# Projections: the second tile's rotary queries are turned in the next group, and every later turn moves by one product

### Which function is being tuned?

```python
h_l = rmsnorm(x_lat, norm1_g[i]) * (1 + sc1_l) + sh1_l
q = (rmsnorm(h @ w_dq, g_q) @ w_uq).reshape(B, L, MLA_HEADS, MLA_NOPE + MLA_ROPE)
q_nope, q_rope = q[..., :MLA_NOPE], q[..., MLA_NOPE:]
kv_a = h @ w_dkv
c_kv = rmsnorm(kv_a[..., :MLA_KV_RANK], g_kv)
k_rope = kv_a[..., None, MLA_KV_RANK:]
q_rope = apply_rope(q_rope, ang)
k_rope = apply_rope(k_rope, ang)
```

### What was edited?

TensorE turns the first tile's rotary queries of the group before at the end of a pass as it did, and those of the second tile in the next pass, after the first query product. The turns of the query latents move behind the first KV product, those of the KV latents behind the second query product, and the first half of the turns of x behind the second KV product. ScalarE and VectorE take the banks in the same new order. In VectorE's queue the second tile's subtractions stand behind the normalisation of x and the first four gate columns.

```diff
+        def older(g):
+            return not (isinstance(g, int) and g < 2)
...
 ScalarE, group:
                     prep()
                     q_stats(g, 0)
+                if older(g):
+                    qr_fills(fill(g - 1, T_QR), g - 2, 1)
+                kv_stats(g, 0)
                 if old:
                     q_fills(fill(g, T_CQ), g - 1)
-                kv_stats(g, 0)
+                if latent:
+                    q_stats(g, 1)
                 if old:
                     kv_fills(fill(g, T_CKV), g - 1)
                 if latent:
-                    q_stats(g, 1)
                     h_fills(fill(g, T_X), c_next, 0, par)
                 kv_stats(g, 1)
...
                     q_copy(g - 1, 1)
-                    qr_fills(fill(g, T_QR), g - 1)
+                    qr_fills(fill(g, T_QR), g - 1, 0)
...
 VectorE, group:
                     prep(n)
                     gate_columns(g, 0, 4)
+                if older(g):
+                    qr_fills(fill(g - 1, T_QR), g - 2, 1)
+                if latent:
+                    gate_columns(g, 4, DC)
                 if old:
                     q_fills(fill(g, T_CQ), g - 1)
                 if latent:
                     q_normed(n + 1, 0)
-                    gate_columns(g, 4, DC)
...
                     rotate_queries(g - 1, 1)
-                    qr_fills(fill(g, T_QR), g - 1)
+                    qr_fills(fill(g, T_QR), g - 1, 0)
...
 TensorE, group:
                 if latent:
                     q_down(g, 0, par)
+                if older(g):
+                    transpose_qr(g - 2, fill(g - 1, T_QR), 1)
+                kv_down(g, 0, par)
                 if old:
                     transpose_q(g - 1, fill(g, T_CQ))
-                kv_down(g, 0, par)
+                if latent:
+                    q_down(g, 1, par)
                 if old:
                     transpose_kv(g - 1, fill(g, T_CKV))
+                kv_down(g, 1, par)
                 if latent:
-                    q_down(g, 1, par)
                     pe.wait_ge(xn_ready, TG * g + 2 * TG)
                     transpose_x(fill(g, T_X), 0)
-                kv_down(g, 1, par)
-                if latent:
                     pe.wait_ge(acc_ready, g + 1)
...
                     q_up(g - 1, 1)
-                    transpose_qr(g - 1, fill(g, T_QR))
+                    transpose_qr(g - 1, fill(g, T_QR), 0)
```

More of the change, by code:

```diff
@@ L370, in q_copy, with qr_fills @@
                                scale=1 / WS).then_inc(q_raw_ready, 1)
[L372 to L377, removed]
+            def qr_fills(n0, g, j):
+                for u in range(2):
+                    act.wait_ge(t_full, n0 + 2 * j + u + 1)
+                    act.activation(qrT[:, 4 * u:4 * u + 4, ds(g * G + j * P, P)],
+                                   tb[u][:, :].rearrange("p (h t) -> p h t", h=4), ACT.Copy).then_inc(t_copied, 1)
             mod_rows_copy(0)
@@ L432, in _ @@
             group(NGL, 1)
+            qr_fills(fill(NGL, T_QR), NGL - 1, 1)
             kv_fills(CTX_FILL, NGL)
@@ L544, in rotate_queries, with qr_fills @@
                 rotate(q_raw[:, :, :], cs, sn, q_rot[:, j, :, 0:ROPE], q_rot[:, j, :, ROPE:2 * ROPE], HEADS, q_rot_ready)
[L546 to L552, removed]
+            def qr_fills(n0, g, j):
+                for u in range(2):
+                    dve.wait_ge(t_copied, n0 + 2 * j + u + 1)
+                    lo = qrT[ROPE:P, 4 * u:4 * u + 4, ds(g * G + j * P, P)]
+                    dve.tensor_tensor(lo, tb[u][ROPE:P, :].rearrange("p (h t) -> p h t", h=4), lo,
+                                      ALU.subtract).then_inc(t_free, 1)
             ROOTS = 1 + 2 * TG
@@ L674, in q_up, with transpose_qr @@
                 ins.then_inc(qr_full, 1)
[L676 to L683, removed]
+            def transpose_qr(g, n0, j):
+                pe.wait_ge(q_rot_ready, TG * g + j + 2)
+                for u in range(2):
+                    pe.wait_ge(t_free, n0 + 2 * j + u - 1)
+                    for v in range(4):
+                        ins = pe.transpose(tb[u][:, v * P:(v + 1) * P], q_rot[:, j, 4 * u + v, :], ident[:, :])
+                    ins.then_inc(t_full, 1)
             def group(g, par):
@@ L728, in _ @@
             group(NGL, 0)
+            transpose_qr(NGL - 1, fill(NGL, T_QR), 1)
             transpose_kv(NGL, CTX_FILL)
```

### Where does the old version spend its time?

One profiled execution on the slowest core, in us unless ns is written; L12 is line 12 of the kernel. 1 busy time (PEld: TensorE's weight loads), 2 busy tenths in 40 slices (PEclk: granted clock), 3 DMA queues, 4 the chain that ended last, 5 costly groups with the idle time before them and its releaser, 6 DMA issues. The chain is left out here.

```text
span 2737.7 us, 56277 instructions
## 1 busy us (share of the span) xinstructions
PE 2463.8 (90%) x18693; PEld 1463.4 (53%) x18694; DVE 1638.0 (60%) x2879; ACT 1466.5 (54%) x2197; POOL 1126.7 (41%) x737
## 2 busy tenths in 40 slices
PE   6888879999999999999999969986599999999991
PEld 2455546666566666666665645553355555555550
DVE  3566645454555545455554535556689787886873
ACT  3566545565564655566564623232567566655653
POOL 0000026355453545455353520022366666665661
PEclk9999999999999999999999989997799999999996
DMA  7222128587684858678484883342999999998977
GB/s 267 93 93 92 46 58 164 110 156 149 117 153 94 170 99 160 128 141 159 96 161 94 163 221 120 127 139 93 318 337 355 321 307 293 336 344 263 316 213 272
DMA packets 767096, 502.17 MB, mean 183 GB/s; under 512 B 622483, under 2 KB 640571, under 8 KB 766993
## 3 DMA queue, kind: packets, MB, share of 16 engines
q1 hardware_dynamic: 742544, 458.17, 61.5%
q0 software_dynamic: 24496, 43.30, 7.3%
HBM read 303.82 MB, written 56.74 MB: 132 GB/s over the span
## 5 line engine op out<-in xcount | busy, mean ns | idle before, releaser
L874 POOL TENSOR_TENSOR attend_split<-attend_prob,attend_split 128x1024 f16<-128x1024 f32 (+1 forms) x256 | 601.6, 2371 | 600.3 <-ACT attend_split L932 600.3
L925 ACT ACTIVATE attend_prob<-attend_s_ps,attend_neg_max 128x1024 f32<-128x1024 f32 (+1 forms) x384 | 343.2, 897 | 410.2 <-DVE attend_neg_max L1025 410.2
L1019 DVE TENSOR_REDUCE attend_mx<-attend_s_ps 128x1 f32<-128x512 f32 (+1 forms) x640 | 393.1, 635 | 127.8 <-PE attend_s_ps L1140 113.2
L1152 PE MATMUL attend_o_ps<-attend_v,attend_pT 128*128 128x256 f16 x2304 | 399.0, 274 | 23.7 <-DMA attend_pT<-attend_split 20.2
L1154 PE MATMUL attend_o_ps<-attend_v,attend_pT 128*128 128x128 f16 x2304 | 391.5, 220 | 0.0
L932 ACT ACTIVATE attend_split<-attend_prob 128x1024 f16<-128x1024 f32 (+1 forms) x256 | 297.2, 1161 | 4.1
L2166 PE MATMUL experts_gu_ps<-gate_up_hi,experts_xThi 128*64 128x512 f16 x1280 | 252.4, 384 | 13.7 <-DVE gate_up_lo L1846 11.7
L1152 PEld LDWEIGHTS attend_o_ps<-attend_v,attend_pT 128*128 128x128 f16 x2304 | 226.7, 98 | 55.9 <-DMA attend_pT<-attend_split 18.9
L2166 PE MATMUL experts_gu_ps<-gate_up_lo,experts_xThi 128*64 128x512 f16 x1280 | 251.2, 381 | 0.0
L2166 PE MATMUL experts_gu_ps<-gate_up_hi,experts_xTlo 128*64 128x512 f16 x1280 | 251.2, 381 | 0.0
L1997 POOL DMA_INDIRECT x<-experts_y_out,experts_target x80 | 197.0, 2463 | 131.3 <-DVE experts_y_out L2104 112.1
(11 more groups left out here) (284 smaller groups left out, 4725.3 us busy)
## 6 DMA issues: line engine op xcount, KB each, us to landing
shared<-in_w_up SPq DMA_DIRECT2D x64, 1024.0 KB, 10.0
down_raw<-in_w_down SPq DMA_DIRECT2D x64, 1024.0 KB, 10.8
shared<-in_w_gate SPq DMA_DIRECT2D x32, 1024.0 KB, 7.9
gate_raw<-in_w_gate SPq DMA_DIRECT2D x32, 1024.0 KB, 9.6
shared<-in_mod_w SPq DMA_DIRECT2D x8, 2048.0 KB, 8.1
project_x_t<-in_xc SPq DMA_DIRECT2D x9, 1024.0 KB, 8.6
attn<-attend_o_out SPq DMA_DIRECT2D x128, 64.0 KB, 1.6
gate_up_hi<-attn SPq DMA_DIRECT2D x16, 512.0 KB, 3.9
```

Source lines behind the costliest of these rows:

```text
L874: pool.tensor_tensor(split[part][par][:, 1, :], prob[:, cols[part][0]:cols[part][1]], split[part][par][:, 0, :], ALU.subtract).then_inc(lo ...
L925: act.activation(prob[:, k0:k1], row[:, k0:k1], ACT.Exp, bias=neg_max[:, 1:2], scale=SOFTMAX_SCALE, accum_out=rsum[:, n:n + 1]).then_inc(s ...
L1019: step.did(dve.tensor_reduce(mx[:, c:c + 1], s_ps[:, c, 0:SB[c][1]], AX.X, ALU.max))
L1152: pe.matmul(o_ps[:, 0:2 * VD], pT[part][par][:, j, :], v[:, key, :, :].rearrange("p a n -> p (a n)"), start=(key == 0), stop=False)
```

### How long did it take before?

| | |
|---|---|
| time before, median of 3 runs | 2745.47 us (2743.97 to 2751.61) |
| the profiled execution, its own time | 2739.33 us |
| its span | 2737.7 us |
| TensorE busy over the span | 90% |
| VectorE, ScalarE busy over the span | 60%, 54% |
| a fetch of x (1024 KB), issue to landing | 8.6 us |
| ScalarE, squares and root of a group's x, 191.34 to 193.99 us | 2.65 us |
| TensorE waits for `qrT` L551 at the rotary turns (L682) | 21.9 us, 8 times |

### What did the forecast say?

TensorE was taken to set the pace in the projections: a pass of about 32.8 us instead of 34.3, seven such passes giving some 10 us, everything behind unchanged. Forecast 2735 us, range 2721 to 2745 us.

### Faster or slower?

The edit cost 0.71% of the run time.

The changed kernel takes 2763.14 us (median of 10 runs, 2754.91 to 2774.85), the kernel before 2743.53 us (10 runs, 2736.54 to 2751.61). The ratio is 1.0071, with a 95% interval of 1.0056 to 1.0086: slower by about 19.6 us.

The account below looks back on a forecast made before the run.

Parts of the forecast that it names:

- the old wait: TensorE's stop at each pass's end before the second tile's rotary turns: claimed to disappear, about 2.7 us a pass.
- little is won there: At the last pass of the projections: little gain claimed, since no new query product follows; seven passes give some 10 us.
- a wait of TensorE for the banks: At the query-latent turns: most of the removed wait claimed to come back, as 1.2 to 1.7 us.
- The five terms: TensorE's path from x's last turn to the query-latent turns: 2.6, 2.4, 5.2, 1.0, 3.3, given as about 15.3 us.
- VectorE's 17 us: From x's last turn until both banks are free: fetch 8.6, squares 2.7, normalising 1.6, columns 2.85, subtractions 1.3 us.
- the next x lands 8.6 us later: First term of VectorE's path: the next x claimed to land 8.6 us after the last turn of x ends.
- the forecast pass of 32.8 us: One projection pass of the changed kernel: claimed about 32.8 us instead of 34.3.
- about 1 us of slow products: In each projection pass: perhaps 1 us claimed saved on products at a lower rate, beside the 2.7 us wait.
- The rival with late bank releases and later turns of x: In the projections: each costs TensorE 2 us or more, pass grows about 1.3 us, 2755 us; slower by over 0.3%: 0.05.
- Its second half: The rival's claim that the later turns of x cost TensorE a wait of 2 us or more.

### Why was the prediction wrong?

The main cause of the slower time: each pass of the changed kernel fetches x and the 2 MB of modulation weights at the same time, so x lands late, and VectorE frees the turning banks only behind the work on x. With the weights issued ahead of the row store, as soon as their buffer was free, and nothing else altered, the changed kernel took 2734.1 us where the kernel before took 2747.7 (ratio 0.9942), and a pass 31.6 us and not 35.9.

The loss of a pass has two halves. With the row stores moved to GpSimd's queue, a pass took 31.0 us at the full clock. The changed kernel's took 35.9 us: TensorE stood 2.4 us longer for the banks in the mean of five passes, and was busy for 2.5 us more with the same products (31.2 against 28.7 us), since its clock fell to the lower level behind its stops. None of these five passes kept the full clock; their mean grants were 0.91 to 0.95. The second half is not all the fetch's: of the six falls of the clock in them, three follow the wait for the late banks and three the wait of 2 us ahead of the rotary turns, which stood just as long in the kernels in which x landed early.

That the old wait would go was right. The wait of about 2.7 us ahead of the second tile's turns, and their slow run behind it, vanished from the passes that a query product follows. Of 21.9 us 5.9 stayed, in two waits at the end, where none follows; the forecast had said that little is won there. With x landing early, the change is worth 3.2 us a pass (34.2 to 31.0), of which 1.9 us are TensorE's busy time, 30.6 to 28.7 us, by the clock. With the row stores on GpSimd in both, the old order took 2742.5 us and the new one 2735.2 us.

That most of it would come back as a wait of TensorE for the banks, ahead of the query-latent turns, was right in place. TensorE was forecast to come there 15.3 us behind the last turn of x. The five terms given for that add up to 14.5 and not to 15.3 us, so that it fell near the measured 238.55 - 3.21 - 219.73 = 15.6 us is in part luck: the rotary product and the bank wait with its turns, put at 2.6 and 2.4 us, took 3.0 and 3.1. VectorE was forecast to need about 17 us for both banks, and needed 239.10 - 219.73 = 19.4 us. The wait was 3.2 us in that pass and 2.6 us in the mean of six, and not 1.2 to 1.7.

The step that failed is the first term of VectorE's 17 us, "the next x lands 8.6 us later". It landed 11.0 us later: 1.4 us for the issue, 9.5 us for the flight. The other terms of VectorE's path held: squares 2.65 us, normalising 1.55, four columns 2.85, two subtractions 1.3. The 8.6 us were taken from a kernel in which the weights went 2.06 us ahead of x, and were read as the price of a fetch; alone, the same 1 MB takes 4.8 us. The prediction looked only at what x itself waits for, its own turns, and not at SyncE's queue, in which the weights and x stand behind the store of the modulation row, and the store behind a copy by ScalarE that the new order delays. With 2.4 us more for x the forecast pass of 32.8 us becomes 35.2 us. The passes measured took 35.9 us in the mean, 34.75 to 37.4. The rest fits the second thing that the sum left out, the slow clock behind the new stops: the forecast took away about 1 us of slow products and put in none for a new wait. How much of the 0.7 us it is was not separated.

The rival with late bank releases and later turns of x that cost 2 us or more each was near the truth in its numbers (2.6 and 2.0 us in the mean; 2755 us forecast, 2763 measured), and was given too little weight. It did not name the fetch. Its second half did not decide: with the row stores on GpSimd, so that x landed early, the wait of 2 us ahead of the rotary turns was still there in full (14.2 us), and the kernel was faster than before. It is not free, though: the clock fell behind it too in some passes of the changed kernel.

The place of VectorE's subtractions, behind four gate columns, is no second cause. It is a part of the same ring: fetch of x, squares, normalising, columns, subtractions, the turns that need the banks, the rest of TensorE's pass, ScalarE's copy of the row, and the next fetch behind it. With the subtractions moved ahead of the columns, the kernel took 2749.6 us, ratio 1.0014 (0.9997 to 1.0031) to the kernel before; with the row stores moved to GpSimd a pass took 31.0 us, and with the subtractions moved too it still took 31.0 us. A ring like this has no one culprit: the fetch, the squares, the columns and the subtractions all count while it binds, and none does once TensorE's own work is longer.

The projections account for 14.7 of the 19.6 us. The rest is open. The profiled execution of the changed kernel loses 7.9 us between the attention's last reduction and the first scatter of routing slots (1794.7 - 1592.2 = 202.5 us before, 1817.6 - 1607.2 = 210.4 us after). But the kernel before with only its row stores moved to GpSimd also took 210.0 us there (1587.5 to 1797.5), and the changed kernel with the same move 204.0 us (1575.3 to 1779.3). In the seven profiled kernels the stretch is either 202.5 to 204.1 us or 210.0 to 210.4, and both orders of the projections have both. So it goes with neither order; what sets it was not tried.

### What carries over to other kernels?

A time from issue to landing is the time beside whatever else was moving: before using it as a term, ask what is issued next to it, before and after the change. When work is moved on the compute engines, follow every store that waits for it into the queue of the engine that issues it, since all later loads of that queue stand behind it; a load whose buffer is free should be issued ahead of a store whose data is late. And when a consumer frees a buffer only behind work on a freshly fetched tile, the fetch is a part of the consumer's path, whatever slack it had in the old order. Last, when a change moves a stop of TensorE, compare its busy time over whole passes as well as the length of the stop: part of the price is the slower clock behind it.

### What did the hardware show?

1 MB of x took 4.8 us from issue to landing alone, 8.6 us with 2 MB issued 2.06 us ahead, and 9.6 us (median) with them 0.76 us ahead. In the last case 3.15 MB moved at a mean of 315 GB/s over 10 us, which includes an idle start and end.

The Trainium skill, page "DMA: Bandwidth & Descriptors", section "Issuing engines are not separate DMA queues", says that transfers issued from different engines run on the same 16 DMA engines, and that issuing from several of them saves only the time of issuing. The flights agree on the engines: they got shorter when the transfers stood apart in time, by a new order on SyncE alone (4.8 us) just as by the use of GpSimd's queue (4.9 us). For the kernel's time the measurement goes beyond "only the time of issuing": issuing a store of 2 KB from GpSimd also took away the wait of the loads behind it on SyncE, and the changed kernel fell by 28 us (2763.1 to 2735.2), far more than the 0.28 us in which SyncE issues such a store. About 5 us of that is a gain at the start of the projections that the kernel before had from the same move.

After a stop of TensorE of 2.0 us or more the granted clock sometimes fell to 0.50 for two to seven microseconds and sometimes not at all. Behind 2.0 us it stayed at 1.00 in one pass and fell to 0.50 in another of the same kernel; behind 3.29 us it stayed at 1.00. A pass in which it fell once took 1.4 to 1.8 us more than one without (32.4 and 32.75 against 31.0 us).
